# One ring of raw weights for all stages, and squares added in pairs on GpSimd

## The edit

One ring `K.raw` of four slots is kept for the whole kernel. A stage that ends (`following`) loads the next stage's first four units into it, each as soon as its slot is free, and waits for them before its barrier; the next stage's ScalarE cuts them without a wait. The feed-forward cuts its first two weights ahead of all its activations. In a stage's last norm GpSimd adds the squares of tiles 0 and 1, 2 and 3, 4 and 5, and TensorE sums those three, tile 6 and tile 7. The calls of `keep_awake` are shorter: 6 to 1 at the end of stages, 8 to 2 at the start of a feed-forward, 6 to 4 in projections. The projections with the shared ring have four slots in place of six.

```diff
@@ setup
+    K.raw = tile_in_lines(nc, keep, "raw", [P, RAWS, D])
@@ class RowNorm
+    PAIRED = 6
+    def gpsimd(self, pool):
+        for c in range(0, self.PAIRED, 2):
+            pool.wait_ge(self.squared, c + 2)
+            pool.tensor_tensor(self.sq[:, c], self.sq[:, c], self.sq[:, c + 1], ALU.add).then_inc(self.paired, 1)
     def tensor_sums(self, pe, c):
-        pe.wait_ge(self.squared, max(c, 1) + 1)
+        if c < self.PAIRED:
+            if c % 2:
+                return
+            pe.wait_ge(self.paired, c // 2 + 1)
+        else:
+            pe.wait_ge(self.squared, c + 1)
@@ project
+    if ring is not None:
+        ahead = Units(ring, blocks, RAWS)
+    raws, pairs = Units.RAWS if ahead is None else ahead.raws, 3
...
+            for slot in range(RAWS):
+                following.load(sp, slot)
             if loads:
                 sp.wait_ge(others, 16 * len(loads))
+            following.wait(sp)
...
-                keep_awake(pe, K, acc[:, 0, 0:P], 6)
+                keep_awake(pe, K, acc[:, 0, 0:P], 4)
...
-                keep_awake(pe, K, acc[:, 0, 512:512 + P], 6)
+                keep_awake(pe, K, acc[:, 0, 512:512 + P], 1)
@@ class Following
+    def load(self, sp, slot):
+        if slot in self.loads:
+            self.loads[slot](sp).then_inc(self.landed, 16)
+    def wait(self, sp):
+        if self.loads:
+            sp.wait_ge(self.landed, 16 * len(self.loads))
@@ peer_experts
+            for n in range(NK - RAWS, NK):
+                sp.wait_ge(lo_up, n + 1)
+                following.load(sp, n % RAWS)
+            following.wait(sp)
...
-            keep_awake(pe, K, out[:, 1, 0, 0:P], 6)
+            keep_awake(pe, K, out[:, 1, 0, 0:P], 1)
@@ swiglu
-            for n in range(raws):
-                if n == 2:
-                    for x in streams:
-                        if x.load is not None:
-                            sp.dma_start(x.x[:], x.load).then_inc(stream_in, 16)
-                sp.dma_start(raw[:, n], wi[n // 2, :, n % 2]).then_inc(w1_in[n], 16)
+            for x in streams:
+                if x.load is not None:
+                    sp.dma_start(x.x[:], x.load).then_inc(stream_in, 16)
...
+            for f in range(FT - raws, FT):
+                sp.wait_ge(lo_2, f + 1)
+                following.load(sp, (f + at) % raws)
+            following.wait(sp)
...
-                if s == 0:
-                    for chunks in (range(DC // 2), range(DC // 2, DC)):
-                        for j in range(2):
+                for c in range(DC):
+                    norms[s].wait_high(pe, c)
+                    for j in range(2):
+                        if s == c == 0:
                             pe.wait_ge(hi_1, j + 1)
-                            for c in chunks:
-                                norms[0].wait_high(pe, c)
-                                mul(0, j, hi[:, j], 0, 0, c, first=c == 0)
...
+                        mul(0, j, hi[:, j], s, 0, c, first=c == 0 and s == 0)
...
-            keep_awake(pe, K, acc[:, 0, 0:P], 8)
+            keep_awake(pe, K, acc[:, 0, 0:P], 2)
...
-            keep_awake(pe, K, acc[:, 1, 0:P], 6)
+            keep_awake(pe, K, acc[:, 1, 0:P], 1)
...
-            norms[0].scalar_to(act, DC // 2)
             for j in range(2):
-                act.wait_ge(w1_in[j], 16)
-                cut_hi(act, hi[:, j], raw[:, j]).then_inc(hi_1, 1)
+                cut_hi(act, hi[:, j], raw(j)).then_inc(hi_1, 1)
             norms[0].scalar_to(act, DC)
```

More of the change, by code:

```diff
@@ L415, in __init__ @@
         self.root, self.inverse = K.row_root[:, slot], K.row_inverse[:, slot]
-        self.stored, self.squared, self.summed, self.rooted = (
-            st.sem(f"rows{slot}_{x}") for x in ("stored", "squared", "summed", "rooted"))
-    def tensor_sums(self, pe, c):
-        pe.wait_ge(self.squared, max(c, 1) + 1)
+        self.stored, self.squared, self.paired, self.summed, self.rooted = (
+            st.sem(f"rows{slot}_{x}") for x in ("stored", "squared", "paired", "summed", "rooted"))
+    def gpsimd(self, pool):
+        for c in range(0, self.PAIRED, 2):
+            pool.wait_ge(self.squared, c + 2)
+            pool.tensor_tensor(self.sq[:, c], self.sq[:, c], self.sq[:, c + 1], ALU.add).then_inc(self.paired, 1)
+    def tensor_sums(self, pe, c):
+        if c < self.PAIRED:
[4 more added lines that the diff above has]
+            pe.wait_ge(self.squared, c + 1)
         for t in range(TT):
@@ L547, with __init__ @@
     RAWS = 6
-    def __init__(self, ring, blocks):
+    def __init__(self, ring, blocks, preloaded=0):
         self.ring, self.blocks, self.units, self.last_of = ring, blocks, [], []
-        self.preloaded = 0
+        self.raws, self.preloaded = ring.shape[1], preloaded
         for b, blk in enumerate(blocks):
@@ L567, in load @@
         k = blk.x.shape[0]
-        return eng.dma_start(self.view(self.ring[:, n % self.RAWS], n)[1],
+        return eng.dma_start(self.view(self.ring[:, n % self.raws], n)[1],
                              blk.w[c0 * k:c1 * k, blk.c0:blk.c0 + blk.width].rearrange("(c p) n -> p c n", p=k))
     def preload(self, sp, sem):
-        self.preloaded = min(self.RAWS, len(self.units))
+        self.preloaded = min(self.raws, len(self.units))
         for n in range(self.preloaded):
@@ L577, in preload, with project @@
             sp.wait_ge(sem[n], 16)
-def project(nc, K, name, blocks, sources=lambda st: (), loads=(), ahead=None, beside=None, rows=None):
-    raws, pairs = Units.RAWS, 3
+def project(nc, K, name, blocks, sources=lambda st: (), loads=(), ahead=None, ring=None, beside=None, rows=None, following=()):
+    if ring is not None:
+        ahead = Units(ring, blocks, RAWS)
+    raws, pairs = Units.RAWS if ahead is None else ahead.raws, 3
     with stage(nc, name) as st:
@@ L602, in project @@
         rows = rows and rows(st, acc[:, 0, 0:TT])
+        following = Following(st, following)
         block = st.ctx.enter_context(nc.Block())
@@ L689, in _ @@
                 s.gpsimd(pool)
+            if rows:
+                rows.gpsimd(pool)
         @block.scalar
@@ L778, in residual_units, with project_residual @@
                    gate=None if gate is None else gate[:, 4 * n:4 * n + 4]) for n in range(2)])
-def project_residual(nc, K, name, units, x):
-    project(nc, K, name, units.blocks, lambda st: [Cut(st, "x", x, K.xp)], ahead=units,
+def project_residual(nc, K, name, units, x, following):
+    project(nc, K, name, units.blocks, lambda st: [Cut(st, "x", x, K.xp)], ahead=units, following=following,
             rows=lambda st, total: RowNorm(st, K, 0, K.x, st.sb("sq", [P, DC, T]), total))
@@ L1129, in preload, with __init__, feed_forward_loads, projection_loads @@
             sp.wait_ge(sem[k], 16)
-def mixer_peer(nc, K, dram, layer, mixer, beside):
+class Following:
+    def __init__(self, st, loads):
+        self.loads, self.landed = dict(loads), st.sem("following")
+    def load(self, sp, slot):
[4 more added lines that the diff above has]
+            sp.wait_ge(self.landed, 16 * len(self.loads))
+def feed_forward_loads(K, wi, at):
+    return [((n + at) % RAWS,
+             lambda sp, n=n: sp.dma_start(K.raw[:, (n + at) % RAWS], wi[n // 2, :, n % 2])) for n in range(RAWS)]
+def projection_loads(K, w, widths):
+    at = [sum(widths[:n]) for n in range(len(widths))]
+    units = Units(K.raw, [Proj(w, c0, width, K.xp[:], "f", None) for c0, width in zip(at, widths)])
+    return [(n, lambda sp, n=n: units.load(sp, n)) for n in range(RAWS)]
+def mixer_peer(nc, K, dram, layer, mixer, beside, following):
     name = f"peer{layer}"
     with ExitStack() as keep:
-        raw = tile_in_lines(nc, keep, f"{name}_raw", [P, RAWS, D])
         mix = tile_in_lines(nc, keep, f"{name}_mix", [P, DC, T])
-        mixer(nc, K, dram, mix, FirstUnits(raw, dram[f"l{layer}_w_out"]))
-        peer_experts(nc, K, name, layer, dram, raw, mix, beside)
+        mixer(nc, K, dram, mix, FirstUnits(K.raw, dram[f"l{layer}_w_out"]))
+        peer_experts(nc, K, name, layer, dram, K.raw, mix, beside, following)
 def key_scores(ring):
     return ring[:].rearrange("p r (a n) -> p (r a) n", n=NK).rearrange("p (t a) n -> p t a n", t=TT)
-def peer_experts(nc, K, name, layer, dram, raw, mix, beside):
+def peer_experts(nc, K, name, layer, dram, raw, mix, beside, following):
     down, up, w_mod = dram[f"l{layer}_down"], dram[f"l{layer}_up"], dram["w_mod"][layer]
@@ L2589, in mla_moba @@
         ], sources, [(K.rows[:], dram["rows"].partition_broadcast(P))],
-            beside=Latents(K, kpe, turned_key, key_squares, angles, qd4, kd4))
+            ring=K.raw, beside=Latents(K, kpe, turned_key, key_squares, angles, qd4, kd4))
         turn_heads(nc, K, qc, kv, turned_key, key_squares, angles, qd4, kd4, qt, kt, qpt, kpt, causal)
@@ L2661, in __init__, with swiglu @@
         self.x, self.gain, self.shift, self.gate, self.pair, self.load = x, gain, shift, gate, pair, load
-def swiglu(nc, K, name, wi, wo, streams):
```

(65 more changed lines are left out.)

## The program it belongs to

```python
def rmsnorm_2(x, g):
    x32 = x.astype(jnp.float32)
    y = x32 * lax.rsqrt(jnp.mean(x32 * x32, axis=-1, keepdims=True) + RMS_EPS)
    return y.astype(x.dtype) * g
...
def swiglu(h, wi, wo):
    a, u = jnp.split(h @ wi, 2, axis=-1)
    return (jax.nn.silu(a) * u) @ wo
...
        x = x + 0.5 * m[2] * swiglu(modulate(x, norm_g[l, 0], m[0], m[1]), ffn1_wi[l], ffn1_wo[l])
        ...
            y, yc = mixer_ab(h, hc, ...)        # even layer
            y = pool_mixer(h, w_pool[o], ...)   # odd layer
        x = x + m[5] * y
        x = x + 0.5 * m[8] * swiglu(modulate(x, norm_g[l, 2], m[6], m[7]), ffn2_wi[l], ffn2_wo[l])
```

## Baseline

| | |
|---|---|
| median of 3 runs | 3245.74 us (3243.2 to 3256.68) |
| profiled execution | 3226.6 us, span 3224.9 us |
| TensorE busy | 3136.4 us (97%) |
| VectorE busy | 2179.0 us (68%) |
| ScalarE busy | 1582.2 us (49%) |
| GpSimd busy | 267.9 us (8%) |
| mean share of the DMA engines, q1 | 51.5% |
| mean granted TensorE clock | 0.971 |

### Profiler output for the unedited kernel

The page is one execution under the profiler, slowest core; times in us unless marked ns, Lnnn a source line. Parts: engine busy times, 40 slices in busy tenths (PEclk is TensorE's granted clock), DMA queues, the critical chain, the costliest instruction groups (busy, mean ns, idle before and its releaser), DMA issues. The chain is left out here.

```text
span 3224.9 us, 66804 instructions
## 1 busy us (share of the span) xinstructions
PE 3136.4 (97%) x26026; PEld 3065.2 (95%) x26026; DVE 2179.0 (68%) x3611; ACT 1582.2 (49%) x2733; POOL 267.9 (8%) x167
## 2 busy tenths in 40 slices
PE   9899999999999899999999999999998899999998
PEld 9799999999998799999999999999986799999898
DVE  4669888889995659888778885332255455554654
ACT  5264566655454654566655554222244344444443
POOL 0126300000000026300000000000010000000000
PEclk9899999999998999999999998999998799999999
DMA  5245544478895245544479883222150145455354
GB/s 181 75 158 184 184 146 142 158 253 291 286 367 197 77 162 192 196 142 142 166 274 316 312 314 121 95 98 98 65 170 15 53 150 195 156 184 176 130 192 142
DMA packets 172779, 560.66 MB, mean 174 GB/s; under 512 B 22480, under 2 KB 31440, under 8 KB 172000
## 3 DMA queue, kind: packets, MB, share of 16 engines
q1 hardware_dynamic: 172640, 558.82, 51.5%
HBM read 557.71 MB, written 1.05 MB: 173 GB/s over the span
## 5 line engine op out<-in xcount | busy, mean ns | idle before, releaser
L235 ACT ACTIVATE peer_e_hi<-peer_raw 128x1024 fp32r<-128x1024 f32 x560 | 591.2, 1056 | 382.9 <-PE peer_e_out L1447 315.0
L239 DVE TENSOR_TENSOR peer_e_lo<-peer_raw,peer_e_hi 128x1024 fp32r<-128x1024 f32 x498 | 610.8, 1227 | 183.7 <-ACT peer_e_hi L235 178.3
L239 DVE TENSOR_TENSOR ffn_lo<-ffn_raw,ffn_hi 128x1024 fp32r<-128x1024 f32 x256 | 312.8, 1225 | 464.6 <-ACT ffn_hi L235 464.6
L235 ACT ACTIVATE ffn_hi<-ffn_raw 128x1024 fp32r<-128x1024 f32 x264 | 280.2, 1063 | 525.6 <-PE ffn_acc L2831 332.7
L1443 PE MATMUL peer_e_out<-x_normed,peer_e_hi 128*128 128x256 f32 x2048 | 494.7, 283 | 0.2 <-ACT peer_e_hi L235 0.2
L1444 PE MATMUL peer_e_out<-x_normed,peer_e_hi 128*128 128x256 f32 x2048 | 483.2, 278 | 0.0
L1509 PE MATMUL peer_e_out<-peer_h_pair,peer_e_hi 128*128 128x256 f32 x2048 | 477.9, 276 | 3.3 <-ACT peer_e_hi L235 2.9
L1510 PE MATMUL peer_e_out<-peer_h_pair,peer_e_hi 128*128 128x256 f32 x2048 | 477.6, 276 | 0.0
L1509 PEld LDWEIGHTS peer_e_out<-peer_h_pair,peer_e_hi 128*128 128x128 f32 x2048 | 384.4, 188 | 4.0 <-issue 4.0
L1443 PEld LDWEIGHTS peer_e_out<-x_normed,peer_e_hi 128*128 128x128 f32 x2048 | 385.7, 188 | 0.4 <-issue 0.4
L1444 PEld LDWEIGHTS peer_e_out<-x_normed,peer_e_hi 128*128 128x128 f32 x2048 | 385.8, 188 | 0.0
(11 more groups left out here) (630 smaller groups left out, 6097.8 us busy)
## 6 DMA issues: line engine op xcount, KB each, us to landing
peer_raw<-in_l_down SPq DMA_DIRECT2D x256, 512.0 KB, 3.5
peer_raw<-in_l_up SPq DMA_DIRECT2D x256, 512.0 KB, 4.9
ffn_raw<-in_ffn_wi SPq DMA_DIRECT2D x176, 512.0 KB, 3.6
peer_e_ring<-in_w_mod SPq DMA_DIRECT2D x144, 512.0 KB, 5.3
ffn_raw<-in_ffn_wo SPq DMA_DIRECT2D x88, 512.0 KB, 3.5
l_in_raw<-in_l_w_in SPq DMA_DIRECT2D x39, 512.0 KB, 4.4
peer_raw<-in_l_peer_w_query SPq DMA_DIRECT2D x32, 512.0 KB, 3.5
wg_in_raw<-in_w_in SPq DMA_DIRECT2D x26, 512.0 KB, 4.2
```

Source lines behind the costliest of these rows:

```text
L235: return act.activation(hi, v, ACT.Copy)
L239: return eng.tensor_tensor(lo, v, hi.bitcast(F32), ALU.subtract)
```

## A guess before measuring

TensorE, busy for 97% of the span, was taken as the bound, with the change acting at handovers. 8 x 1.9 + 4 x 3.5 + 2 x 4.3, about 38 us, less 6 gave 32: 3214 us, range 3201 to 3230.

## On the chip

Run time went down by 1.3%.

| | before | changed |
|---|---|---|
| median | 3244.47 us (4 runs) | 3201.73 us (4 runs, 3193.91 to 3211.05) |
| ratio, 95% interval | | 0.9869 (0.9823 to 0.9916) |
| the same in a later session | 3246.41 us (10 runs) | 3210.54 us (4 runs), 0.9889 (0.9862 to 0.9917) |
| profiled execution, span | 3226.6 us, 3224.9 us | 3205.99 us, 3204.3 us |
| TensorE busy | 3136.4 us | 3118.5 us |

The kernel is 42.7 us faster, and 35.9 us on the second occasion.

What follows compares the result with a forecast made beforehand.

Steps and rivals of the forecast that it cites:

- The stage starts: Four feed-forward starts: weights already there are cut sooner, TensorE reaches GpSimd's lows about 3.5 us earlier each, more at ctx.
- The inputs: Inputs of layer 1 and the window stage: ScalarE's transfer wait behind the barrier, some 4.3 us each, goes.
- The stage ends: Eight stage ends: six keep-awakes cut to one move the barrier about 1.7 us sooner; with the pairs, 1.9 us each.
- The pairs: Sums of squares at stage ends: three fewer TensorE tiles, but GpSimd must follow the last pair; 0.2 us per stream.
- The deduction of 6 us: Taken off the sum: pulled-forward work partly at the 1.2 GHz level, and possible late projection transfers with four ring slots.
- The way to the other side: Fewer keep-awakes hold the clock low some 10 us longer at eight handovers, 5 us each, giving about 3254 us.

Runs made afterwards that it cites:

- the ring alone: Changed kernel with TensorE summing all eight squares and old keep-awake lengths, leaving only shared ring, early loads and earlier cuts: 3222.82 us against 3244.63 us before, ratio 0.992.

## Afterwards

### Why the prediction was right, and where its steps were off

**The main cause.** The kernel gained 42.7 us (3244.47 to 3201.73 us) because its handovers between stages became shorter, while the long loops kept their work. Added up from the traces, the four parts of the handovers (starts of the feed-forwards, squares to root, root to barrier, input projections) went from 304.0 to 263.3 us, 40.7 us less. Of that 22.5 us come from having the next stage's weights on chip at its start and cutting them first (13.3 us in the four feed-forward starts, 9.2 us in the two input projections), 13.7 us from shorter keep-awake products at stage ends, and 4.5 us from the sums of squares in pairs. With the shared ring and the earlier cuts alone the kernel took 3222.8 us, and with the short keep-awakes alone 3225.8 us, against 3244.6 us. In the four parts these two gains add up: 25.4 and 11.3 us alone, 37.2 us together.

**How near the forecast was.** It gave 3214 us and a range from 3201 to 3230 us. The first 3201.7 us lie at the fast edge of that range, and the same kernel's 3210.5 us in the later session well inside. Its single runs went from 3193.9 to 3216.4 us, so a distance of a few us says little, and several terms below missed in opposite directions.

**The stage starts, forecast 4 x 3.5 us.** Right in size: 13.3 us, with 3.3 us at ffn1_0, for which somewhat more than 3.5 was expected. The path was right too: at ffn1_1 GpSimd's low parts started 3.9 us sooner behind the barrier, and TensorE reached them 3.2 us sooner. But early transfers with ScalarE's old order (four activation tiles ahead of the first weight) leave 91.6 of 94.6 us; with the weight cuts first the changed kernel gains the other 10.2 us. How much the early transfers would give in the kernel before, whose TensorE loop took the tiles in another order, was not run. At ffn1_1 the first scaled tile comes only 2.2 us behind the barrier, and two cuts take 2.0 us, so a weight that is already there can be cut while ScalarE would stand idle.

**The inputs, forecast 2 x 4.3 us.** 9.2 us in sum, 3.0 at layer 1 and 6.2 at the window stage. The sum was near by luck, as the two errors cancel. In both TensorE's first product came 3.8 us sooner. At layer 1 the stage lost 0.8 us of that again, and the window stage gained over 2 us more in its next products (the ring alone gave 3.4 and 6.5 us). Why the two differ was not tested.

**The stage ends, forecast 8 x 1.9 us.** 18.2 us in place of 15.2. The forecast took 1.7 us at each of eight ends for the keep-awakes. There are only seven ends with them, since the pool stage has none (0.94 us from root to barrier before and after), but these gained 2.0 us each on average. The size was read from one end, where the twelve records took 2.39 us and the granted clock fell on the way (1.00 in the 5 us ahead of 2790 us, 0.70 from there to the barrier). At the end of expert layer 1 they took 2.91 us, at a clock of 0.50, and 1.58 us at a clock of 1.00 in the trace of the ring alone. With long keep-awakes back in the changed kernel root to barrier is 18.6 us against 7.9 us.

**The pairs, forecast 0.2 us per stream.** The end that was read gained just that (1.83 to 1.61 us from last square to root), yet the eight stages gained 4.5 us, 0.56 us each. The forecast took one end for all. At the two expert layers it was 0.85 and 1.14 us. There the squares come every 0.35 us, at the end that was read every 0.39 us, while TensorE needs 0.45 us for a tile; so its sums lay further behind the last square (2.59 and 2.90 us to the root), and fewer tiles count for more. At ffn1_0, with two streams, it was 1.18 us. At the end that was read TensorE waits for GpSimd's pairs of 0.76 us, so it gets 0.2 and not the full 1.36 us. With the pairs taken out of the changed kernel squares to root was 6.2 us longer and all four parts 3.5 us.

**The deduction of 6 us was wrong.** It is the term that did most to make the forecast too slow. It stood for a slower clock under the work pulled forward and for late transfers in a ring of four. Neither came. The low level of the clock held for 172.1 and 182.6 us in the two traces of the changed kernel, and for 184.1 us before. The first 20 us of ffn1_1 had clock 0.80 before, 1.00 with the shared ring and the earlier cuts alone, 0.70 with the short keep-awakes alone, and 0.84 with all of it. So the work pulled forward raised the clock, and the shorter keep-awakes lowered it. The Trainium skill (TensorE: Matmul & The Clock Gate, "What's actually happening") says that activity releases the throttle. The trace agrees in these rows: TensorE is busy for 19.2 of the 20 us at clock 0.84, and for 16.4 of them at 0.70. And in the input projections, with four slots in place of six, ScalarE waited for no transfer any more, and they were 9.2 us shorter. Without the deduction the sum was 38 us; the parts measured are 40.7, the whole 42.7 and 35.9 us.

**The way to the other side.** The prediction's counter-case was that shorter keep-awakes leave the clock at its low level some 10 us longer at each of eight handovers, which costs 5 us each and eats the gain. With the short keep-awakes alone the low level held 18.6 us longer in the whole trace, not 80, and the kernel was 18.8 us faster: starts and squares to root were 2.6 us longer, against 13.5 us gained from root to barrier.

**What the sum left out.** The early transfers also have a price, which the forecast put at nothing. The window stage's output projection and the pool mixer issue the next stage's four transfers behind their own. From barrier to last square the first took 28.5 and 29.4 us in the two traces without early transfers, and 29.7 to 30.5 us in the six with them; the pool mixer took 22.9 and 23.2 us, and 23.6 to 24.3 us. In the pool mixer VectorE waited 0.4 and 0.8 us for its own small table, and 1.2 to 1.8 us with them. That is some 2 us, which the four parts don't count. No run took these transfers out by themselves.

### What to carry to other kernels

At a handover, ask of each engine what it still does when the last result is there: filler products that outlast the reciprocal were a plain cost on the path here (13.5 us over seven stage ends), although shortening them lowered the clock. Once a transfer no longer ends a wait, look again at the order on the engine behind it, because most of the gain can hang on it (10.2 of 13.3 us here). And read a term at several of its places before multiplying it.

### What the runs showed of the hardware

A long loop of products in this kernel runs at one of two spacings, at the same granted clock of 1.00, and which one differs between executions of the same kernel. In the second half of expert layer 1, products of 256 columns start every 113 ns before and every 118 ns in the changed kernel's first trace, and the phase takes 348.7 us or 362.0 us. Ten us of it as stretches, before, changed, and changed again:

```profile
1700.00:1710.00 10.00, 10.00 (x90) 10.00 (x89) 8.82 (x14) 5.13 (x8) 0.00 (x0) 1.00 0.94 349
```

```profile
1700.00:1710.00 10.00, 10.00 (x87) 10.00 (x86) 8.58 (x12) 4.60 (x8) 0.00 (x0) 1.00 0.86 317
```

```profile
1700.00:1710.00 10.00, 10.00 (x90) 10.00 (x90) 8.79 (x14) 4.60 (x8) 0.00 (x0) 1.00 0.90 327
```

90 products in 10 us or 87. The second and third are one and the same kernel. The page's totals for this line over both expert layers take only three values in eight traces; these are before, changed, and the ring alone, with neither layer, one, and both at the wider spacing:

```profile
L1509 PE MATMUL peer_e_out<-peer_h_pair,peer_e_hi 128*128 128x256 f32 x2048 | 477.9, 276 | 3.3 <-ACT peer_e_hi L235 2.9
```

```profile
L1563 PE MATMUL peer_e_out<-peer_h_pair,peer_e_hi 128*128 128x256 f32 x2048 | 486.4, 279 | 3.2 <-ACT peer_e_hi L236 2.9
```

```profile
L1563 PE MATMUL peer_e_out<-peer_h_pair,peer_e_hi 128*128 128x256 f32 x2048 | 495.0, 281 | 3.1 <-ACT peer_e_hi L236 2.9
```

Of the 48 second halves of expert layers and feed-forwards in the eight traces 17 ran at 118 ns, and each of the six stages was seen at both. This is the main reason why the two profiled executions differ by 20.6 us only, where the parts differ by 40.7: the second half of expert layer 1 gave back 13.4 of the 20.1 us that are missing. Of the rest 2.8 us lie in layer 0's mixer, which took 54.4 to 57.3 us over the eight traces, with the shared ring and without it. The spacing would also account for much of the spread between executions (3221.9 to 3267.2 us for the kernel before in one session), but that was not counted in executions without a trace, and what picks the spacing is open. The Trainium skill (TensorE: Matmul & The Clock Gate, "Wait — 56ns, not 53.3ns?") gives columns over 2.4 GHz plus about 2.5 ns for products back to back, which for 256 columns would be an estimated 109 ns. In these loops, where each product also loads its weights, 113 ns was the shortest that one kept up.
